# Expert rows of u and v fetched together, and finished slot by slot

## The chip, the cores and the metric

The kernel runs on the eight cores of one Trainium2 chip. Every core runs the same program on 32 of the 256 tokens, and the cores don't exchange anything. The metric is the device time of the slowest core, in microseconds, as the median of three runs.

Each core has five engines that run their own instruction streams and wait for each other on semaphores: TensorE (PE) multiplies matrices into PSUM; VectorE (DVE) and ScalarE (ACT) work on elements; GpSimd (POOL) here issues the gathers, whose row numbers lie in memory; SyncE (SP) issues the weight transfers. Sixteen transfer engines move the bytes for all of them.

## The reference

One layer of an encoder for 256 tokens of width 2048: a layer norm, one wide input product, neighbourhood attention, gated linear attention, two projections, an output product, a second norm, and then the part that matters here, a layer of many small experts ("peer"), before the last norm. With the outer loops left out:

```
q = (x @ w_q)                           # 8 heads, two halves of 128 each
sc = q . sub_keys                       # 128 keys for each half
val, idx = top_k(sc, 16)                # the 16 best of each half
cand = val[0][:, None] + val[1][None]   # 16 x 16 pairs
top_val, top_pos = top_k(cand, 16)      # the 16 best pairs: an expert is row*128 + column
gate = softmax(top_val)
hid = einsum('td,ted->te', x, u[expert])        # 128 experts for each token
w = gate * gelu(hid)
y = einsum('te,ted->td', w, v[expert])
```

There are 16,384 experts, each with one row of u and one of v, of 2048 float32 values (8 KB). A core's 32 tokens make 4096 picks; some experts are picked by more than one token of the core.

## The kernel before

**Weights.** All weights arrive in tiles of 128 x 2048 float32 (1 MB), two to a transfer, in one fixed order, `STREAM`, through a ring of ten tile places (`weight_ring`). SP issues a pair as soon as PE has used the pair five places ahead (`tile_used`). The last tiles are the sixteen of `pg` and the two of `ple`.

**Which experts.** Lines 1336 to 1380 find the picks on DVE and leave their numbers in `expert_index`: 128 partitions (four pairs of heads by 32 tokens) by 32 columns. A column is a *slot*: 128 picks, one for each partition.

**u.** POOL issues one gather for each slot (L448): row `expert_index[p, g]` of u goes to partition p. The homes of the 32 slots of u are half of `x_normed`, half of `h_features` and six tile places of the weight ring as they come free. `hidden_of(g)` (L1508), one DVE instruction over 128 x 2048, multiplies a slot by the tokens' rows (`rows`) and sums each partition to one hidden value.

**v, each expert once.** Meanwhile the kernel finds the set of distinct experts. The picks are coded as one-hot rows and columns (L1408, L1409); PE counts each expert's picks (`count_experts`), turns the codes (`turn_picks`), gives each expert that was picked a rank (`rank_experts`) and looks up the rank of every pick (`look_up`); DVE takes the ranks (`take_ranks`, L1435), and splits them into a tile and a line. `list_experts` on PE and `take_list` on DVE turn that into `expert_index_once`: 32 columns of 128 places in which each distinct expert stands once, and an empty place holds a number that is out of range, so that the gather leaves it out. These steps stand between the `hidden_of` calls of DVE, at places given by the table `beside`, and behind certain weight tiles on PE, by the table `after`.

**The second half.** When all 32 hidden values are there, ACT takes their gelu in two halves, `expert_weights` on DVE multiplies by the gate, `place_weights` on PE moves the weights to the places of the distinct experts, and then PE adds the 32 tiles of v (four matmuls of 32 x 512 each, side by side), each when it has landed (`gathered`) and before its home takes another (`rows_used`). POOL issues the v gathers (L472) behind the u gathers; from the fifth on at most a few are under way (`CLOSER`).

**The end.** DVE adds the residual, PE and ACT form the sums of the last norm, and SP stores 256 KB.

## Time and profile before

| what | before |
|---|---|
| time, median of 3 runs | 766.58 us (765.77 to 767.54) |
| profiled execution, own time | 765.42 us |
| its span, core 0, the slowest | 763.6 us |
| spans of the eight cores | 760.5 to 763.6 us |
| PE busy, share of the span | 510.7 us, 67% |
| DVE, POOL, ACT busy | 187.5, 100.1, 66.3 us |
| bytes by hardware queue and by software queue | 189.67 MB and 64.44 MB |
| read from memory | 257.92 MB, 338 GB/s over the span |

The span runs from the first to the last instruction of a core; the time of an execution is a little longer. A busy PE isn't PE at its peak. The shares are means over stages with different limits, so that what counts in a stage is which wait ends last there. In all rows a tile is named by what the program calls it; where two names share memory the row may show the other's: the codes of the picks stand under `decays` and `decay_logs`, their ranks under `picks_by_token`, the tokens' rows under `x_normed`.

### The profile page before, as it was taken

The numbers are of one execution on the slowest core, as the hardware profiler recorded it, in microseconds if no ns is written. First come the engines' busy times: TensorE is split into PE (matmuls) and PEld (weight loads), VectorE is DVE, ScalarE is ACT, GpSimd is POOL, SyncE is SP. The second block draws the span as 40 slices with busy tenths as digits, with TensorE's granted clock in tenths as the row PEclk, the third lists the DMA queues.
The fourth block names the chain that finished last, engine by engine and source line by source line (L and its number), as shares of the span: only waits on it lengthen the run. The fifth ranks groups of instructions, "written<-read, shape, count | busy, mean of one in ns | idle before, by whom it ended". The sixth has DMA issues, their size and how long they took to land.

```text
span 763.6 us, 6944 instructions; the slowest of 8 cores (760.5 to 763.6 us)
## 1 busy us (share of the span) xinstructions
PE 510.7 (67%) x3035; PEld 237.2 (31%) x3035; DVE 187.5 (25%) x355; ACT 66.3 (9%) x110; POOL 100.1 (13%) x106
## 2 busy tenths in 40 slices
PE   1999777777998689889655555765565070077665
PEld 1557444344685333222100101111033070071000
DVE  5227000003111001000000001003848999720001
ACT  2234200000020011010000000001020000010000
POOL 0000300000000000000000000000041477443330
PEclk9969989988999978777755565766576655558555
DMA  8999999999999999999999999999999999999994
GB/s 252 348 343 336 342 347 341 341 332 338 337 348 339 346 345 341 345 341 336 342 345 336 348 342 347 344 347 336 340 342 334 337 343 340 340 330 329 326 335 156
DMA packets 23138, 254.56 MB, mean 333 GB/s; under 512 B 3124, under 2 KB 3252, under 8 KB 3638
## 3 DMA queue, kind: packets, MB, share of 16 engines
q1 hardware_dynamic: 13636, 189.67, 72.9%
q0 software_dynamic: 9472, 64.44, 25.0%
q8 instruction: 24, 0.39, 0.2%
q14 instruction: 6, 0.05, 0.0%
HBM read 257.92 MB, written 0.26 MB: 338 GB/s over the span
## 4 chain that ended last, share of the span: by engine, by line
DMA 57%; PE 26%; DVE 12%; issue 2%; ACT 2%; POOL 1%; DVEq 0%; POOLq 0%; ACTq 0%
DMA weight_ring<-weights 41%; PE psum L481 25%; DMA weight_ring<-peer_v,expert_index_once 10%; DVE weight_ring L1508 3%; DMA weight_ring<-peer_u,expert_index 2%; DMA x_normed<-peer_v,expert_index_once 2%; DMA h_features<-peer_v,expert_index_once 1%; POOL weight_ring L448 1%; DMA x_normed<-x_in 1%; DVE h_features L1435 1%; DVE norm_stats L1123 1%; DVE h_features L1508 1%; DVE decays L1465 1%; DVE decay_logs L1409 1%; DVE decays L1408 1%
## 5 line engine op out<-in xcount | busy, mean ns | idle before, releaser
L481 PE MATMUL psum<-h_features,weight_ring 128*128 128x256 f32 (+1 forms) x512 | 106.4, 371 | 19.8 <-DMA weight_ring<-weights 19.8
L481 PEld LDWEIGHTS psum<-h_features,weight_ring 128*128 128x128 f32 x512 | 92.6, 210 | 42.4 <-DMA weight_ring<-weights 19.0
L481 PE MATMUL psum<-weight_ring,transposed_a 128*32 128x512 f32 x384 | 74.2, 897 | 45.3 <-DMA weight_ring<-weights 44.0
L481 PE MATMUL psum<-weight_ring,h_features 128*32 128x512 f32 (+1 forms) x640 | 68.8, 555 | 20.7 <-DMA weight_ring<-weights 20.5
L481 PE MATMUL psum<-decay_logs,decays 128*128 128x32 f32 (+2 forms) x160 | 31.3, 392 | 63.4 <-DVE decay_logs L1500 44.9
L481 PE MATMUL psum<-weight_ring,decay_logs 128*32 128x256 f32 (+1 forms) x192 | 52.5, 568 | 6.0 <-DMA weight_ring<-weights 6.0
L1508 DVE SCALAR_TENSOR_TENSOR weight_ring<-weight_ring,x_normed 128x2048 f32<-128x2048 f32 x24 | 54.3, 2287 | 6.8 <-DMA weight_ring<-peer_u,expert_index 6.7
L481 PEld LDWEIGHTS psum<-decay_logs,decays 128*128 128x128 f32 (+1 forms) x160 | 30.8, 296 | 66.0 <-issue 46.7
L481 PE MATMUL psum<-weight_ring,expert_weight_sel 128*32 128x512 f32 x192 | 37.5, 888 | 18.0 <-DMA weight_ring<-peer_v,expert_index_once 16.9
L448 POOL DMA_INDIRECT x_normed<-peer_u,expert_index x4 | 4.8, 1198 | 317.8 <-DVE expert_index L1380 316.9
L448 POOL DMA_INDIRECT weight_ring<-peer_u,expert_index x24 | 39.6, 1648 | 29.5 <-DVE weight_ring L1508 24.7
L481 PEld LDWEIGHTS psum<-weight_ring,transposed_a 128*32 128x32 f32 x384 | 11.8, 137 | 94.3 <-DMA weight_ring<-weights 63.7
L481 PE MATMUL psum<-weight_ring,transposed_b 128*32 128x512 f32 x128 | 27.2, 998 | 19.5 <-DMA weight_ring<-weights 18.8
L481 PEld LDWEIGHTS psum<-weight_ring,h_features 128*32 128x32 f32 x640 | 18.1, 116 | 55.9 <-DMA weight_ring<-weights 30.8
L472 POOL DMA_INDIRECT weight_ring<-peer_v,expert_index_once x24 | 28.4, 1183 | 38.3 <-DMA weight_ring<-peer_v,expert_index_once 18.3
L481 PEld LDWEIGHTS psum<-weight_ring,decay_logs 128*32 128x32 f32 (+1 forms) x192 | 16.5, 156 | 44.8 <-issue 38.9
L1190 DVE TENSOR_SCALAR keys_by_feature<-psum,constants 128x256 f32<-128x256 f32 (+1 forms) x8 | 2.9, 428 | 82.0 <-PE psum L481 82.0
L481 PE MATMUL psum<-weight_ring,na_out_t 128*32 128x512 f32 x64 | 14.3, 1041 | 10.8 <-DMA weight_ring<-weights 10.8
L481 PEld LDWEIGHTS psum<-weight_ring,expert_weight_sel 128*32 128x32 f32 x192 | 5.2, 132 | 49.2 <-DMA weight_ring<-peer_v,expert_index_once 43.3
L435 POOL DMA_DIRECT2D x_normed<-keys x1 | 0.5, 541 | 143.2 <-PE psum L481 143.2
L481 PE MATMUL psum<-weight_ring,decays 128*32 128x512 f32 x128 | 18.4, 701 | 0.0
L497 PE MATMUL psum<-tables,x_normed 128*128 128x128 f32 x32 | 7.3, 424 | 15.7 <-ACT x_normed L947 15.1
(258 smaller groups left out, 381.4 us busy)
## 6 DMA issues: line engine op xcount, KB each, us to landing
weight_ring<-weights SPq DMA_DIRECT2D x89, 2048.0 KB, 26.1
x_normed<-x_in SPq DMA_DIRECT2D x2, 1024.0 KB, 8.6
x_normed<-keys POOLq DMA_DIRECT2D x1, 1024.0 KB, 14.1
weight_ring<-peer_u,expert_index POOLq DMA_INDIRECT x24, 18.8
weight_ring<-peer_v,expert_index_once POOLq DMA_INDIRECT x24, 10.4
na_bias_table<-na_bias POOLq DMA_DIRECT2D x1, 320.0 KB, 10.0
decays<-w_rank SPq DMA_DIRECT2D x1, 256.0 KB, 17.0
out<-folded_tmp SPq DMA_DIRECT2D x1, 256.0 KB, 2.2
```

The lines of the kernel that those rows point to most:

```text
L435: pool.dma_start(key_t, keys).then_inc(keys_landed, 16)
L448: pool.indirect_dma_start(out=rows_slot(n), out_offset=None, in_=peer_u, in_offset=bass.IndirectOffsetOnAxis(ap=experts[:, g:g + 1], axis= ...
L472: pool.indirect_dma_start(out=rows_slot(n), out_offset=None, in_=peer_v, in_offset=bass.IndirectOffsetOnAxis(ap=experts_v[:, g:g + 1], axi ...
L481: return pe.matmul(dst, lhs, rhs, start=start, stop=stop, skip_group_check=True)
L497: ins = pe.transpose(bank(c // 2, c % 2 * T + tt * P, c % 2 * T + (tt + 1) * P), xn[:, a:a + P], ident)
L1123: ins = dve.bn_stats(ln_st[:, (tt * 4 + q) * 6:(tt * 4 + q + 1) * 6], xn[:, tt * D + q * FW:tt * D + (q + 1) * FW])
L1190: ins = dve.tensor_scalar(dst[:, fb * step:fb * step + tokens], bank(fb // 2, o, o + tokens), column(at + fb), None, ALU.add)
L1408: dve.tensor_tensor(by_token(row_of, P), along(iota_all, P), spread_by(row_p, P), ALU.is_equal)
L1409: dve.tensor_tensor(by_token(col_of, P), along(iota_all, P), spread_by(col_p, P), ALU.is_equal).then_inc(picks_coded, 1)
L1435: ins = dve.scalar_tensor_tensor(out=looked[:, at % 16 * P:(at % 16 + 1) * P], in0=bank(1 + n % 3, t * P, (t + 1) * P), scalar=1.0, in1=co ...
L1465: ins = dve.tensor_tensor(by_token(place_of, P)[:, t], along(iota_all, P)[:, t], spread_by(line_p, P)[:, t], ALU.is_equal)
L1508: dve.scalar_tensor_tensor(out=rows_slot(g), in0=rows_slot(g), scalar=1.0, in1=rows, op0=ALU.mult, op1=ALU.mult, accum_out=hidden[:, g:g + ...
```

## The change

u and v are laid side by side in one tensor, `experts_in`, so that an expert is one row of 16 KB. A slot is fetched once, u and v together, and is finished when it has landed: hidden sum, gelu, weight, addition. The set of experts that are kept apart is now only those that are picked at least twice by the 29 slots behind the first three (`PLAIN`), up to 511 of them: each is fetched once into four shared tiles. A marked pick gets a row number out of range in its own slot, and weight zero. For a shared tile, every one of its 128 experts is multiplied by all 32 tokens on PE, which needs the u half turned first.

There are 36 *units* now: own slots 0 to 11, then shared tiles and own slots in turn (S0, 12, S1, 13, S2, 14, S3), then own slots 15 to 29, 31 and 30. Seven homes of 2 MB hold them: all of `x_normed`, all of `h_features` and the five pairs of the ring. The u half of slot 31 is fetched ahead of slot 30, its v half last. The tokens' rows move to `keys_by_feature`, and the gates' norm moves behind the marks. From the diff:

```diff
-ROWS_RING = 6
+PLAIN = 3
+SHARED = 4
+SHARED_AFTER = (11, 12, 13, 14)
+LATE_V, LAST = SLOTS - 1, SLOTS - 2
+HOMES = 7
+FETCHES = ([(n, "both") for n in range(len(UNITS) - 2)] +
+           [(OWN_AT[LATE_V], "u"), (OWN_AT[LAST], "both"), (OWN_AT[LATE_V], "v")])
-CLOSER = ((14, 4), (4, 5))
+CLOSER = ((26, 3), (14, 4))
+LIST_AT = 3
...
-            for n in range(2 * SLOTS):
+            for at, (n, part) in enumerate(FETCHES):
+                kind, g = UNITS[n]
+                if n == 1:
+                    pool.wait_ge(picks_kept, 1)
+                elif 2 <= n < HOMES:
+                    pool.wait_ge(tile_used, 2 * (PAIRS - RING // 2 + n - 2) + 2)
+                elif n >= HOMES and part != "v":
+                    pool.wait_ge(rows_used, ADDED_AT[n - HOMES])
+                if (kind, g) == (OWN_TILE, PLAIN):
+                    pool.wait_ge(own_ready, 1)
+                if (kind, g) == (SHARED_TILE, 0):
+                    pool.wait_ge(shared_ready, 1)
...
+            def hidden_of_shared(n, j):
+                pe.wait_ge(gathered[n % HOMES], 16 * (n // HOMES + 1))
+                pe.wait_ge(list_taken, 1)
+                for q in range(4):
+                    if 4 * j + q >= 2:
+                        pe.wait_ge(u_taken, 4 * j + q - 1)
+                    for i in range(4):
+                        a = (4 * q + i) * P
+                        ins = pe.transpose(bank(q % 2, i * P, (i + 1) * P), of_u(n, a, a + P), ident)
+                    ins.then_inc(u_turned, 1)
+                if j > 0:
+                    pe.wait_ge(shared_gelu, j)
+                for k in range(KC):
+                    if k % 4 == 0:
+                        pe.wait_ge(u_taken, 4 * j + k // 4 + 1)
+                    ins = mm(bank(6, 0, OWN), turned_u[:, k * P:(k + 1) * P],
+                             t_a[:, k % 4 * P + k // 4 * OWN:k % 4 * P + (k // 4 + 1) * OWN], k == 0, k == KC - 1)
+                ins.then_inc(shared_hidden, 1)
+            def add_rows(n, first, last):
+                kind, g = UNITS[n]
+                if kind == OWN_TILE:
+                    pe.wait_ge(gathered[n % HOMES], 16 * (n // HOMES + 1))
+                    pe.wait_ge(weights_ready, HIDDEN_AT[g] + 1)
...
+                else:
+                    pe.wait_ge(shared_weights, g + 1)
...
-            after[AT["pg", 12]].append(count_experts)
-            after[AT["pg", 13]].append(turn_picks)
-            after[AT["pg", 14]].append(rank_experts)
-            after[AT["pg", 15]].append(look_up)
-            after[AT["ple", 1]] += [last_gains, list_experts]
+            after[AT["pg", 13]] += [turn_picks, count_experts, rank_experts, look_up]
+            after[AT["ple", 1]].append(last_gains)
...
-            place_weights()
-            pe.wait_ge(weights_ready, 2)
+            for n, (kind, g) in enumerate(UNITS):
+                if n == LIST_AT:
+                    list_experts()
+                if kind == SHARED_TILE:
+                    hidden_of_shared(n, g)
+                    continue
+                if g == LATE_V:
+                    continue
+                add_rows(n, n == 0, False)
+                if n and UNITS[n - 1][0] == SHARED_TILE:
+                    add_rows(n - 1, False, False)
+            add_rows(OWN_AT[LATE_V], False, True)
...
-                line.step(dve.tensor_scalar(held, bank(0, 0, P), 1.0, None, ALU.min))
+                line.step(dve.tensor_scalar(held, bank(0, 0, P), 1.5, None, ALU.is_gt))
...
+            def mark_shared():
+                dve.wait_ge(lookup_taken, OWN // 4)
+                line.step(dve.tensor_scalar(flag_p, rank_p, 0.5, None, ALU.is_gt))
+                line.step(dve.transpose(flags[:], flag_p))
+                dve.scalar_tensor_tensor(out=experts_own[:], in0=flags[:], scalar=4.0 * NKEYS * NKEYS, in1=experts_f[:],
+                                         op0=ALU.mult, op1=ALU.add).then_inc(own_ready, 1)
...
+            hold_experts()
+            split_ranks()
+            for n in range(OWN // 4):
+                take_ranks(n)
+            mark_shared()
+            dve.wait_ge(own_ready, 1)
+            beside = {0: [split_places, code_tiles], 1: [lambda: code_places(0)], 2: [lambda: code_places(1)],
+                      3: [residual], 4: [take_list]}
+            for i, g in enumerate(HIDDEN_ORDER):
                 hidden_of(g)
+                if i:
+                    weights_of(HIDDEN_ORDER[i - 1])
+                n = OWN_AT[g]
+                if i and UNITS[n - 1][0] == SHARED_TILE:
+                    weights_of_shared(UNITS[n - 1][1])
```

Three places of the instruction streams show what moved. First DVE behind the coding of the picks, before (`x_normed`, `h_features` and `weight_ring` are homes of u; `rows_gathered_n` says that a home has landed; `short_taken` are banks given back):

```order
L1409 TENSOR_TENSOR decay_logs<-constants,picks_by_token 128x4096
L1508 SCALAR_TENSOR_TENSOR x_normed,hidden<-x_normed 128x2048 [waits rows_gathered_0,short_taken_7,short_taken_6]
L1415 TENSOR_SCALAR rank_tables<-psum 128x128 [waits experts_counted]
L1416 TENSOR_REDUCE small<-rank_tables 128x1 [waits dve_line]
L1417 TENSOR_SCALAR rank_tables<-ones,small 128x128 [waits dve_line]
L1508 SCALAR_TENSOR_TENSOR h_features,hidden<-h_features,x_normed 128x2048 [waits rows_gathered_1]
L1422 CAST expert_ranks<-psum 128x128 [waits experts_ranked]
```

And the same place now, where L1528 takes the ranks of the picks and L1512 to L1519 split them:

```order
L1498 TENSOR_TENSOR decay_logs<-constants,picks_by_token 128x4096
L1504 TENSOR_SCALAR rank_tables<-psum 128x128 [waits experts_counted,short_taken_7,short_taken_6]
L1505 TENSOR_REDUCE small<-rank_tables 128x1 [waits dve_line]
L1506 TENSOR_SCALAR rank_tables<-ones,small 128x128 [waits dve_line]
L1512 SCALAR_TENSOR_TENSOR folded_tmp<-psum,rank_tables 128x128 [waits experts_ranked]
L1514 SCALAR_TENSOR_TENSOR folded_tmp<-folded_tmp 128x128 [waits dve_line]
L1516 CAST expert_ranks<-folded_tmp 128x128 [waits dve_line]
L1517 TENSOR_SCALAR expert_ranks<-expert_ranks 128x128 [waits dve_line]
L1518 TENSOR_SCALAR expert_ranks<-expert_ranks 128x128
L1519 CAST rank_tables<-expert_ranks 128x256 [waits dve_line]
L1528 SCALAR_TENSOR_TENSOR decays,picks_by_token<-psum,decay_logs 128x128 [waits ranks_looked_up]
```

The hidden sums have moved behind the whole chain of ranks and marks, which no longer waits for a landed slot.

Second PE, where before the weights were placed and the first tiles of v added (`expert_weight_sel` are the weights):

```order
L481 MATMUL psum<-decay_logs,decays 128x32 [waits weights_placed,light_taken_4]
L481 MATMUL psum<-decay_logs,decays 128x32 x31
L481 MATMUL psum<-weight_ring,expert_weight_sel 32x512 [waits rows_gathered_8,expert_weights_ready]
L481 MATMUL psum<-weight_ring,expert_weight_sel 32x512 x3
L481 MATMUL psum<-weight_ring,expert_weight_sel 32x512 [waits rows_gathered_9]
L481 MATMUL psum<-weight_ring,expert_weight_sel 32x512 x3
```

And now, from the last products of the first shared tile on (`decay_logs` holds its turned u, `gla_att_back` the weights of shared tiles):

```order
L534 MATMUL psum<-transposed_a,decay_logs 128x32 [waits u_taken]
L534 MATMUL psum<-transposed_a,decay_logs 128x32 x3
L534 MATMUL psum<-weight_ring,expert_weight_sel 32x512 [waits expert_weights_ready,rows_gathered_6]
L534 MATMUL psum<-weight_ring,expert_weight_sel 32x512 x3
L534 MATMUL psum<-weight_ring,gla_att_back 32x512 [waits shared_weights]
L534 MATMUL psum<-weight_ring,gla_att_back 32x512 x3
L852 MATMUL psum<-tables,x_normed 128x128 [waits u_taken,list_taken,rows_gathered_0]
L852 MATMUL psum<-tables,x_normed 128x128 x3
```

Between the products of a shared tile and the first transposes (L852) of the next stand the additions of own slot 12 and of the shared tile, which wait for DVE.

Third DVE at the same place now; the fences above have no counterpart of it in the kernel before, where the hidden sums follow one another (L1508, with other homes):

```order
L1615 SCALAR_TENSOR_TENSOR decays,hidden<-weight_ring,keys_by_feature 128x2048 [waits rows_gathered_6]
L1621 TENSOR_SCALAR expert_weight_sel<-tables,hidden,expert_gate_own 128x32 [waits gelu_done]
L1628 TENSOR_TENSOR gla_att_back<-gla_att_back,gla_att 128x32 [waits shared_gelu]
L1615 SCALAR_TENSOR_TENSOR decays,hidden<-h_features,keys_by_feature 128x2048 [waits rows_gathered_1]
L1621 TENSOR_SCALAR expert_weight_sel<-tables,hidden,expert_gate_own 128x32 [waits gelu_done]
```

The first row is the hidden sum of slot 12, the second the weights of slot 11, the third the weights of shared tile S0, the fourth the hidden sum of slot 13, and only the fifth the weights of slot 12, for which PE's addition of slot 12 waits.

## Rows read from the trace of the kernel before

**Rows 1.** The page, forty slices: busy tenths of PE, its clock, transfers.

```profile
PE   1999777777998689889655555765565070077665
...
PEclk9969989988999978777755565766576655558555
DMA  8999999999999999999999999999999999999994
GB/s 252 348 343 336 342 347 341 341 332 338 337 348 339 346 345 341 345 341 336 342 345 336 348 342 347 344 347 336 340 342 334 337 343 340 340 330 329 326 335 156
```

**Rows 2.** The page, transfer queues: packets, MB, share of sixteen engines.

```profile
q0 software_dynamic: 9472, 64.44, 25.0%
```

**Rows 3.** The page, transfers issued: line, count, KB each, us to landing.

```profile
x_normed<-keys POOLq DMA_DIRECT2D x1, 1024.0 KB, 14.1
...
na_bias_table<-na_bias POOLq DMA_DIRECT2D x1, 320.0 KB, 10.0
```

**Rows 4.** Timeline, all engines: start us, us, engine line op [idle before <-releaser].

```profile
548.75 1.01 POOL L448 DMA_INDIRECT x_normed<-peer_u,expert_index  x1 [316.88 <-DVE expert_index L1380]
...
559.79 1.94 PE L481 MATMUL psum<-weight_ring,transposed_a 128*32 128x512 f32 x8 [4.73 <-DMA weight_ring<-weights]
...
563.41 2.29 DVE L1508 SCALAR_TENSOR_TENSOR x_normed<-x_normed 128x2048 f32<-128x2048 f32 x1 [4.85 <-DMA x_normed<-peer_u,expert_index]
...
565.62 0.29 DVE L1415 TENSOR_SCALAR rank_tables<-psum 128x128 bf16<-128x128 f32 x1
...
566.84 4.03 ACT L1071 ACTIVATE keys_by_feature<-psum 128x512 bf16<-128x512 f32 x8 [23.78 <-PE psum L481]
...
578.83 2.29 DVE L1508 SCALAR_TENSOR_TENSOR weight_ring<-weight_ring,x_normed 128x2048 f32<-128x2048 f32 x1 [2.06 <-DMA weight_ring<-peer_u,expert_index]
...
588.61 2.38 PE L481 MATMUL psum<-weight_ring,p_t_own 128*32 128x512 f32 x16
...
646.53 2.29 DVE L1508 SCALAR_TENSOR_TENSOR x_normed<-x_normed 128x2048 f32<-128x2048 f32 x1 [0.21 <-DMA x_normed<-peer_u,expert_index]
```

**Rows 5.** Groups of DVE by form: out<-in (shapes) xcount | busy us, mean ns | idle before.

```profile
L1435 DVE SCALAR_TENSOR_TENSOR h_features<-psum,decay_logs 128x128 f32<-128x128 f32 x32 | 7.1, 285 | 0.0
```

**Rows 6.** Timeline of PE: transposes, counts, weight loads, additions.

```profile
15.09 3.65 PE L497 MATMUL psum<-tables,x_normed 128*128 128x128 f32 x16 [15.09 <-ACT x_normed L947]
...
204.16 0.60 PE L634 MATMUL psum<-tables,folded_tmp 128*128 128x128 f32 x4
...
216.89 2.05 PE L481 MATMUL psum<-gla_att,x_normed 128*128 128x128 f32 x16
...
561.66 3.60 PE L481 MATMUL psum<-decay_logs,decays 128*128 128x128 bf16 x32
...
673.01 13.84 PE L481 MATMUL psum<-decay_logs,decays 128*128 128x32 f32 x64 [44.91 <-DVE decay_logs L1500]
...
717.48 1.06 PE L481 MATMUL psum<-weight_ring,expert_weight_sel 128*32 128x512 f32 x8 [1.19 <-DMA weight_ring<-peer_v,expert_index_once]
...
754.97 1.93 PE L481 MATMUL psum<-weight_ring,expert_weight_sel 128*32 128x512 f32 x8 [0.27 <-DMA weight_ring<-peer_v,expert_index_once]
```

**Rows 7.** Windows: us, busy of PE, PEld, DVE, ACT, POOL, clock, DMA, GB/s.

```profile
673.00:687.00 14.00, 13.84 (x64) 13.71 (x64) 0.12 (x1) 2.52 (x3) 5.68 (x6) 0.50 0.99 333
...
692.00:698.80 6.80, 6.80 (x68) 1.93 (x64) 0.00 (x0) 0.00 (x0) 1.74 (x2) 1.00 0.99 335
...
705.70:754.00 48.30, 31.95 (x144) 3.52 (x144) 0.00 (x0) 0.00 (x0) 14.87 (x15) 0.57 0.96 322
```

**Rows 8.** Timeline of ACT and DVE behind the hidden sums.

```profile
670.92 0.22 ACT L1079 ACTIVATE hidden<-hidden 128x16 f32<-128x16 f32 x1 [45.48 <-DVE weight_ring L1508]
671.17 0.19 DVE L1498 TENSOR_TENSOR hidden<-hidden,expert_gate 128x32 f32<-128x32 f32 x1 [0.28 <-ACT hidden L1079]
```

**Rows 9.** Timeline of POOL, and the store among the issues.

```profile
699.22 0.99 POOL L472 DMA_INDIRECT weight_ring<-peer_v,expert_index_once  x1 [4.31 <-PE psum L481]
...
out<-folded_tmp SPq DMA_DIRECT2D x1, 256.0 KB, 2.2
```

299 lines of the change are left out of this document (170 added, 129 removed).

## The prediction

> **What bounds the kernel now.** I read the slices of the page first, then its queues, then the end of the timeline. The slices show the transfer engines at nine tenths or more in every slice but the first and the last, at 329 to 348 GB/s [rows 1], and TensorE (PE) mostly at five to nine tenths. So until near its end this kernel lasts as long as its bytes do, and no compute engine sets the time. The expert stage begins when GpSimd (POOL) issues the first gather at 548.75 us and lasts until the last row addition on PE, 754.97 to 756.90 [rows 4, 6]; behind it come only the closing norm and the store. A change there can act in three ways: on the bytes, on gaps between them, and on the tail after the last one.
>
> **Bytes.** The software queue moved 64.44 MB [rows 2]. Without the keys and the bias, 1.05 and 0.33 MB [rows 3], and p's 0.03 MB, that is 63.03 MB: 32 slots of 128 rows of u at 8 KB (33.55 MB), and 29.47 MB of v, 3598 distinct experts. The split after the change is not in the trace; I counted it over the picks that the reference's inputs give. The count gives the same 3598 for core 0, and for after: 384 rows in the three plain slots, 2892 single picks, 394 experts picked twice or more, so 3670 rows of 16 KB, 60.13 MB (the other cores 3652 to 3723 rows). That is 2.90 MB less. Rate: slot 2 of u had landed at 578.83 and slot 24 at 646.53 [rows 4], 22 slots of 1.049 MB in 67.70 us, 3.08 us each, 341 GB/s. The gain is 2.90 MB / 341 GB/s = **8.5 us**. Whether rows are 8 or 16 KB I count as nothing: the weight stream, in 16 KB rows, ran at the same rate [rows 1]. A unit of the 33 transfers behind the plain slots holds 3286 / 33 = 99.6 rows, 1.63 MB, **4.78 us**.
>
> **The handover from weights to gathers.** Three plain gathers, 6.29 MB or as much as six slots of before, go out at once; the fourth waits for the marks. In before the weights and six slots had landed by 578.83 + 3 x 3.08 = 588.1 (the last weights had come before 588.61, where PE takes them without a wait) [rows 4]. That is how long the transfers are covered. The marks: the pair of tiles with pg 13 arrived at 559.79; 2.3 us more is my estimate, because the first slot, 1.05 MB in 14.7 us beside the weights (a fifth of the flow) [rows 4], comes in doubled rows. Then 2 x 1.94 us of tiles, 4.0 for turning the picks (eight copies by ScalarE, ACT), 3.6 to count, thirteen small steps of 0.29 (3.8), 0.9 for the first lookup group and 7.1 for taking 32 ranks, 0.6 to mark [rows 4 to 6]: 585.9. From a wait's end to flowing bytes I take 0.99 us of POOL plus 1.4 (the store's 2.2 us less 0.8 for its 0.26 MB) [rows 9], 2.4 in all: 588.3 against 588.1, **0 us**, with ends of 0 and 6. Behind it, VectorE (DVE) and PE work off the waiting slots; the expert list, 64 weight loads of the form that took 13.84 us [rows 6], now stands between the third and the fourth addition. By the same adding up the third addition ends near 604, the fourth at 620.3, and the home that it frees gives bytes at 622.7; the units fetched by then last until 588.1 + 7 x 4.78 = 621.6. I take **1 us**, ends 0 and 3.
>
> By the Trainium skill, DMA: Bandwidth & Descriptors (Queues, rings and completion order), each transfer engine goes round robin between its queues a packet at a time. The fifth above is under an even share, so the trace bears the rule out only in part; with even shares the weights would keep half the flow instead of four fifths, and the handover would lose some 4 us, which lies inside the ends.
>
> **The shared tiles.** This is the term that decides. A home of the ring is free when PE has added its unit, and gather n waits for the addition of unit n-7. In the stretch with shared tiles PE and DVE form one closed chain, since each stands in program order: PE turns 16 blocks of u and multiplies them; ACT takes the gelu; DVE makes the shared weights, then the hidden sum of the next own slot, and only then the weights of the slot before it; PE adds that slot, then the shared tile, and only then begins the next shared tile. One such pair costs p:
> - 16 transposes: 3.65 us at 15.09, the slowest of the trace; 16 x 0.15 = 2.4 by the four at 204.16, the quickest [rows 6].
> - 16 products of 128x128 with 32 columns, each two loads: half of the 13.84 us that 64 took at a granted clock of 0.50, the 1.2 GHz level, 6.92; 2 x 2.05 = 4.1 by the sixteen at 216.89, the quickest that load as much [rows 6, 7].
> - gelu 0.22, product 0.19, hidden sum 2.29, weights 0.19, four handovers of about 0.1: 3.3 [rows 4, 8].
> - two additions: 2 x 1.94, as most of them took, or 2 x 1.06, as the one at 717.48 [rows 6].
>
> So p is 17.7 if PE stays at 1.2 GHz and 11.9 if it has 2.4 throughout. Which it will be, no row shows for this mix. Speaking for the lower: while PE loaded 128x128 weights for few columns without a pause, 673 to 687, the clock stayed at 0.50; while it added rows one unit at a time, 706 to 754, the mean was 0.57. Speaking for the upper: while it added units without a pause, 692 to 698.8, the clock stood at 1.00 [rows 7]. In a pair, additions and transposes follow each other without a gap for some 7 us, then come the loads and a pause. I take the middle, **p = 14.5**, and keep both ends.
>
> Then the dates: unit 13 lands at 588.1 + 1 + 11 x 4.78 = 641.7; its hidden sum, the weights of unit 11 and that addition take 4.5, so the first shared tile starts on PE at 646.2 and the fourth has been added at 646.2 + 4p = 704.2. Gather 25 waits for that; its bytes flow at 706.6. Without stalls unit 24 has landed at 588.1 + 1 + 22 x 4.78 = 694.3. The transfers lose **12.3 us**, in three pieces, before units 21, 23 and 25.
>
> **The tail.** In before, the last v landed at 754.97 and PE had added it by 756.90. Now the last fetch is half a unit (2.4 us); the whole unit ahead of it needs, from its landing, 2.29 + 0.22 + 0.19 + 0.3 = 3.0 us of DVE and ACT, then two additions of 1.94: PE ends 6.9 - 2.4 = 4.5 us after the last byte instead of 1.9. **2.5 us**, ends 1 (upper clock) and 3. The norm and the store behind are as before.
>
> **Sum.** -8.5 + 0 + 1 + 12.3 + 2.5 = +7.3 us on the profiled execution's own 765.42 us (span 763.6, the rest lies around it), 772.7; the median of the timed runs, 766.58, stands 1.16 above it: **773.9 us**, said as 773.5. Loads between units, the gelus of ACT and the gates' norm, now behind the marks, are hidden by the transfers' queue; if that cover is gone they cost under 2 us together.
>
> **Rivals.**
> 1. *The clock goes up and the ring never runs dry.* With p = 11.9 the fourth shared tile is added at 693.8 and bytes flow at 696.2: 1.9 lost. -8.5 + 1 + 1.9 + 1 = -4.6, **762 us**; break-even lies at p = 12.7. For it: in slices 5 to 14 PE was at six to nine tenths and its clock at eight or nine [rows 1]. Against: there the products were wide ones, here a third of the pair is loads.
> 2. *PE stays at the lower level.* p = 17.7: the fourth tile at 717.0, 25.1 lost, -8.5 + 1 + 25.1 + 3 = +20.6, **787 us**. For it: the 14 us at 673. Against: two additions and 16 transposes in a row.
> 3. *The gather stops at the handover*, because the marks come after 588.1 and the covering bytes are gone: place, POOL's wait ahead of slot 3. It costs 1 us for each microsecond of the marks behind 585.7; 5 late on top of the forecast, **779 us**; with rival 1's clock the lateness would have to pass 4.6 to make the kernel slower.
> 4. *The change saves no bytes*: only if the marked picks were fetched all the same. The v gathers of before leave repeats out by the same out-of-range index, and 29.47 MB instead of 33.55 shows that it works; under 1%.
>
> **How the numbers follow.** Forecast 0.43 (p from 13 to 16), rival 1 0.34, rival 2 0.13, rival 3 0.10. A measurement of this kernel can tell 0.2%, 1.5 us, from no change. Faster by more: rival 1 but for its edge, 0.30. Same: that edge and the forecast's lower edge, 0.11. Slower: 0.59. For eight in ten the range runs from rival 1's 762, less a microsecond, to just under rival 2's 787: 761 to 786. The likeliest case's own range is 767 to 780.
>
> **What would show it.** Right: the software queue at 60.1 MB for core 0; full slices until about 675, then dents before units 21, 23 and 25, with POOL's gathers released by PE; PE busy at a mixed clock, a shared tile starting every 13 to 16 us; a PE end about 4.5 us after the last landing. Wrong: dents near 588 (rival 3), none at all (rival 1), or a shared tile every 17 us or more (rival 2). If the time between shared tiles is as forecast and the transfers still don't pause, my account of the ring is wrong.

## The result, and the profile after

The changed kernel takes 779.1 us (median of 8 runs, 777.08 to 780.71) against 766.38 (8 runs) for the kernel before: a ratio of **1.0159, 95% interval 1.0141 to 1.0177**, 12.2 us slower by the ratio. The forecast was 773.5 us, with 761 to 786 as the range and 767 to 780 for the likeliest case. The direction held, and in the main the mechanism: the ring of homes runs dry while the shared tiles hold the additions up. But 12.2 us came where 7.3 had been summed, and the steps on the handover, on the flow and on how the ring is freed missed.

The page of the changed kernel (core 5, the slowest now): the slices and the software queue, which answer to [rows 1, 2].

```profile
span 776.8 us, 7375 instructions; the slowest of 8 cores (768.6 to 776.8 us)
DMA  9999999999999999999999999999988999778993
GB/s 287 340 340 339 343 348 344 337 338 339 343 346 343 346 343 343 343 331 339 342 344 343 345 347 343 345 345 332 345 303 270 329 307 338 278 264 270 323 323 138
q0 software_dynamic: 5584, 62.41, 24.0%
```

The bytes fell as counted: 62.41 MB less the 1.41 of keys, bias and p are 61.0 MB, the 3723 rows of this core. But where the kernel before kept its transfers busy from the second slice to the last but one, three places are thin now (dents, in what follows): slices 30 and 31 (303 and 270 GB/s), 33 (307), and 35 to 37 (278, 264, 270).

Core 0 by stretches (us; busy time of PE, PEld, DVE, ACT, POOL; granted clock; share of the transfer engines; GB/s) shows what the three are:

```profile
575.00:590.00 15.00, 8.66 (x69) 3.32 (x67) 14.45 (x65) 2.29 (x4) 5.05 (x4) 0.84 0.84 280
590.00:610.00 20.00, 14.62 (x70) 11.13 (x67) 11.12 (x13) 0.61 (x3) 5.97 (x3) 0.50 0.99 331
610.00:625.00 15.00, 11.16 (x51) 4.14 (x55) 11.63 (x20) 0.81 (x4) 6.59 (x3) 0.53 0.77 281
660.00:710.00 50.00, 35.72 (x236) 20.39 (x228) 17.53 (x24) 8.53 (x23) 11.03 (x9) 0.77 0.74 263
```

The first is the handover, the third the expert list, the fourth the shared tiles; the second lies between the first two. Who waited for whom stands in POOL's timeline of the same core:

```profile
580.15 0.98 POOL L525 DMA_INDIRECT weight_ring<-experts_in,expert_index_own  x1 [24.34 <-DVE expert_index_own L1538]
...
615.85 2.05 POOL L525 DMA_INDIRECT weight_ring<-experts_in,expert_index_own  x1 [14.02 <-PE psum L534]
...
662.84 0.99 POOL L525 DMA_INDIRECT weight_ring<-experts_in,expert_index_own  x1 [12.54 <-PE psum L534]
...
675.48 0.99 POOL L525 DMA_INDIRECT x_normed<-experts_in,expert_index_own  x1 [10.36 <-PE psum L534]
...
688.40 0.99 POOL L525 DMA_INDIRECT weight_ring<-experts_in,expert_index_own  x1 [10.64 <-PE psum L534]
...
701.58 0.99 POOL L525 DMA_INDIRECT weight_ring<-experts_in,expert_index_own  x1 [10.89 <-PE psum L534]
```

The gather at 580.15 waits for the marks; the one at 615.85 for the fourth addition, behind the list; those at 662.84, 675.48, 688.40 and 701.58, 13 us apart, are units 19, 21, 23 and 25, and each waits for the addition of a shared tile. For the last three that was forecast. A dent before unit 19 was not; on core 0 it is the smallest of the four, but clear (share of the transfer engines 0.50, then 0.69 in the next 2.5 us):

```profile
662.50:665.00 2.50, 2.19 (x20) 1.88 (x18) 0.00 (x0) 2.04 (x4) 1.86 (x2) 1.00 0.50 203
```

On PE the chain reads so (same core; first the list, then the addition ahead of the first shared tile, one pair of own slot and shared tile, the next pair's beginning, and at the end the last addition):

```profile
599.33 13.83 PE L534 MATMUL psum<-decay_logs,decays 128*128 128x12 f32 x64
...
646.46 1.94 PE L534 MATMUL psum<-weight_ring,expert_weight_sel 128*32 128x512 f32 x8 [9.71 <-DVE expert_weight_sel L1621]
648.33 3.46 PE L852 MATMUL psum<-tables,weight_ring 128*128 128x128 f32 x16
651.63 4.03 PE L534 MATMUL psum<-transposed_a,decay_logs 128*128 128x32 f32 x32
658.69 1.93 PE L534 MATMUL psum<-weight_ring,expert_weight_sel 128*32 128x512 f32 x8 [3.03 <-DVE expert_weight_sel L1621]
660.37 1.65 PE L534 MATMUL psum<-weight_ring,gla_att_back 128*32 128x512 f32 x8
661.95 1.09 PE L852 MATMUL psum<-tables,x_normed 128*128 128x128 f32 x8
...
763.86 1.96 PE L534 MATMUL psum<-weight_ring,expert_weight_sel 128*32 128x512 f32 x8
```

The addition at 646.46 waits 9.71 us for weights that DVE makes only behind the hidden sum of the next own slot, so the first shared tile begins no earlier than 648.33. Four pairs take from there to 700.77, 13.1 us each (13.3 on core 5).

For the whole account I took, for every core and stretch, the time lost against a flow of 341 GB/s (length less length x GB/s / 341, from rows like those above), and the mean over eight cores. The last two columns are kernels of the next section. The kernel before has one trace, taken beside the changed kernel, so that a loss in us of a later group may hold a part that is its chip's own.

| stretch, us | before | changed | weights_first | split_list |
|---|---|---|---|---|
| 575 to 590, handover | 0.2 | 2.8 | 2.1 | 0.0 |
| 590 to 610 | 0.2 | 1.0 | 1.1 | 0.2 |
| 610 to 625, list | 0.2 | 2.0 | 2.3 | -0.2 |
| 625 to 660 | 0.2 | 1.3 | 0.8 | 0.1 |
| 660 to 710, shared tiles | 1.1 | 11.1 | 1.0 | 0.3 |
| 710 to 740 | 0.7 | 1.5 | 1.1 | 0.8 |

The changed kernel loses 17.1 us more than the one before. The tail adds 1.8 (from the last landing to PE's end 3.8 us on the mean of six cores, 2.0 on core 0 before). The bytes give 7.8 back (63.14 MB on the mean of the cores before, 60.48 now, the software queue of each core less the 1.41 MB, at 341 GB/s). That makes +11.1, and the mean of the eight spans rose by 11.1, from 762.0 to 773.1; so close a match is partly luck, since one GB/s over the 545 us ahead of the table is already 1.6 us. The slowest core, which the time follows, lies 3.7 us over the mean in this execution, 1.6 in that of the kernel before.

### The profile page after: what moved, and what is told of

It reads as the page before. It is cut to its first block, busy times and chain, and to the rows that moved or that the text cites. A ratio compares the mean times of both kernels' runs of the same rounds, so it can differ in the third digit from the quotient of the medians.

```text
span 776.8 us, 7375 instructions; the slowest of 8 cores (768.6 to 776.8 us)
## 1 busy us (share of the span) xinstructions
PE 524.5 (68%) x3195; PEld 246.9 (32%) x3195; DVE 193.7 (25%) x403; ACT 81.2 (10%) x159; POOL 80.6 (10%) x79
## 3 DMA queue, kind: packets, MB, share of 16 engines
q0 software_dynamic: 5584, 62.41, 24.0%
## 4 chain that ended last, share of the span: by engine, by line
DMA 60%; PE 28%; DVE 8%; issue 2%; ACT 2%; POOL 0%; POOLq 0%; DVEq 0%; ACTq 0%
DMA weight_ring<-weights 50%; PE psum L534 27%; DMA weight_ring<-experts_in,expert_index_own 6%; DVE decays L1615 2%; DMA h_features<-experts_in,expert_index_own 2%; DMA x_normed<-experts_in,expert_index_own 1%; PE psum L852 1%; DVE decays L1528 1%; DMA x_normed<-x_in 1%; DVE norm_stats L1206 1%; DVE weight_ring L1615 1%; ACT h_features L1032 0%; POOL weight_ring L525 0%; ACT decay_logs L1150 0%; DVE expert_weight_sel L1621 0%
## 5 line engine op out<-in xcount | busy, mean ns | idle before, releaser
L534 PE MATMUL psum<-h_features,weight_ring 128*128 128x256 f32 (+1 forms) x512 | 110.3, 381 | 17.9 <-DMA weight_ring<-weights 17.9
L534 PEld LDWEIGHTS psum<-h_features,weight_ring 128*128 128x128 f32 x512 | 95.7, 217 | 41.6 <-DMA weight_ring<-weights 19.1
L534 PE MATMUL psum<-weight_ring,decay_logs 128*32 128x256 f32 (+1 forms) x192 | 44.9, 505 | 12.2 <-DMA weight_ring<-weights 12.2
L1615 DVE SCALAR_TENSOR_TENSOR decays<-weight_ring,keys_by_feature 128x2048 f32<-128x2048 f32 x19 | 43.5, 2290 | 31.6 <-DMA weight_ring<-experts_in,expert_index_own 31.6
L525 POOL DMA_INDIRECT weight_ring<-experts_in,expert_index_own x20 | 34.7, 1734 | 96.8 <-PE psum L534 52.4
L534 PEld LDWEIGHTS psum<-weight_ring,transposed_a 128*32 128x32 f32 x384 | 11.9, 136 | 99.2 <-DMA weight_ring<-weights 69.8
L534 PE MATMUL psum<-weight_ring,na_out_t 128*32 128x512 f32 x64 | 13.1, 962 | 11.6 <-DMA weight_ring<-weights 11.6
L1158 ACT ACTIVATE hidden<-hidden 128x1 f32<-128x1 f32 x32 | 6.5, 202 | 118.1 <-DVE decays L1615 98.5
L534 PEld LDWEIGHTS psum<-weight_ring,transposed_b 128*32 128x32 f32 x128 | 4.7, 150 | 40.3 <-DMA weight_ring<-weights 29.5
L534 PE MATMUL psum<-x_normed,expert_weight_sel 128*32 128x512 f32 x40 | 8.8, 966 | 12.8 <-DVE expert_weight_sel L1621 12.8
L534 PEld LDWEIGHTS psum<-decay_logs,decays 128*128 128x128 f32 (+1 forms) x96 | 15.6, 254 | 1.7 <-issue 1.7
L534 PE MATMUL psum<-decay_logs,decays 128*128 128x12 f32 (+1 forms) x96 | 15.8, 319 | 0.0
```

What stands on the lines that cost most here:

```text
L525: pool.indirect_dma_start(out=dst, out_offset=None, in_=src, in_offset=bass.IndirectOffsetOnAxis(ap=index, axis=0), bounds_check=(1 if par ...
L534: return pe.matmul(dst, lhs, rhs, start=start, stop=stop, skip_group_check=True)
L1158: act.activation(hidden[:, SLOTS + g:SLOTS + g + 1], hidden[:, g:g + 1], ACT.Gelu).then_inc(gelu_done, 1)
L1615: dve.scalar_tensor_tensor(out=kept, in0=of_u(n), scalar=1.0, in1=rows, op0=ALU.mult, op1=ALU.mult, accum_out=hidden[:, g:g + 1]).then_inc ...
```

## The experiments

All ratios are to the kernel before on the same chip. The chips differ by up to 12 us in absolute time (that kernel took 763.67, 775.63, 766.24 and 767.79 us beside the four groups), so only ratios are compared between groups; 0.001 is 0.77 us. The changed kernel itself was not timed beside these four groups.

**Are the shared tiles what empties the ring?** Three kernels.

weights_first, on DVE, in the stretch of shared tiles only (indices of own slots in order):

```diff
-                if i:
+                if i and not 12 <= i <= 16:
                     weights_of(HIDDEN_ORDER[i - 1])
+                if 11 <= i <= 15:
+                    weights_of(g)
```

> Only in the stretch with shared tiles, VectorE makes the weights of an own slot straight after its hidden sum, and not after the hidden sum of the next slot. Nothing is left out. Theory 1: the 3.03 us that TensorE waits in each pair between the products and the addition of the own slot go; a pair takes 13.1 - 2.5 = 10 to 11 us, under the 12.7 from which the ring keeps up, and the time falls to 767 to 769 us. Rival, the pair is set by TensorE's own work or by the landing of the slots: a pair stays at 12.5 to 13.3 us and the time at 777 to 780 us.

Measured: ratio 1.0022 (1.0005 to 1.0039); 10.5 us of the 12.2 came back with no work removed. Core 0's PE, the start of the first shared tile, then one pair and the start of the next, and the stretch of the dents:

```profile
636.09 1.09 PE L852 MATMUL psum<-tables,weight_ring 128*128 128x128 f32 x8 [0.24 <-DMA weight_ring<-experts_in,expert_index_shared]
...
658.61 1.35 PE L852 MATMUL psum<-tables,weight_ring 128*128 128x128 f32 x8
...
661.25 3.66 PE L534 MATMUL psum<-transposed_a,decay_logs 128*128 128x32 f32 x32
666.39 1.93 PE L534 MATMUL psum<-weight_ring,expert_weight_sel 128*32 128x512 f32 x8 [1.48 <-DVE expert_weight_sel L1621]
668.07 1.73 PE L534 MATMUL psum<-weight_ring,gla_att_back 128*32 128x512 f32 x8
669.72 1.09 PE L852 MATMUL psum<-tables,weight_ring 128*128 128x128 f32 x8
```
```profile
660.00:710.00 50.00, 28.75 (x168) 12.52 (x168) 24.63 (x29) 6.07 (x19) 20.96 (x11) 0.66 0.96 337
```

The wait for DVE falls from 3.03 to 1.48 us (0.81 to 1.99 in the others), the pair to 11 (four in 43.9 us here), the share in the stretch rises from 0.74 to 0.96. A second thing moved that the expectation doesn't name: own slot 11 has its weights at once too, so that the first shared tile begins at 636.09 us instead of 648.33 (9 to 18 us earlier on the eight cores). By the dates of the prediction either would have been nearly enough: the fourth tile's home gives bytes at 648.33 + 43.9 + 2.4 = 694.6 with the shorter pairs alone, at 636.09 + 52.4 + 2.4 = 690.9 with the earlier start alone, and the transfers need it at 694.3. This run doesn't tell the two apart.

quarter_shared:

```diff
-                for q in range(4):
+                for q in range(1):
...
-                for k in range(KC):
+                for k in range(4):
```

> The hidden sum of a shared tile takes only its first 512 of 2048 features (4 of 16 transposes, 4 of 16 products), so the shared experts' part of the output is left incomplete; everything else stays. Theory 1: a pair falls by three quarters of 7.0 us, to about 8 us, the dents go, 767 to 769 us. Rival, the dents have another cause: 777 to 781 us. If it ends clearly below the spread kernel, the products cost something beside the ring too.

Measured: 1.0022 (1.0005 to 1.0038), the same as weights_first, though it drops three quarters of the work that weights_first does in full. Here DVE keeps the order of the changed kernel, and the first shared tile begins as late as there (642 to 651 us on the eight cores). The pairs take 10.4 us on core 0 (four in 41.7) and not the 8 expected, since PE then waits up to 4.90 us for DVE. So shorter pairs alone are enough, and once the ring doesn't run dry, PE's work on shared tiles costs nothing; what cost was how long a pair held the additions up. The earlier start alone wasn't tried.

spread:

```diff
-SHARED_AFTER = (11, 12, 13, 14)
+SHARED_AFTER = (11, 14, 17, 20)
```

> The shared tiles come after own slots 11, 14, 17 and 20 instead of 11 to 14; the work and the bytes are the same. Theory 1, the ring waits for the pair chain: three own units now lie between two shared tiles, some 19 us of transfers against 13.1 us for the pair and 2 x 2.4 us for two more own slots, so the ring does not run dry, the dents between 660 and 710 us go (10 to 13 us of transfer time in the cores of the changed kernel), and the time falls from 779 to 767 to 769 us. Rival, the dents come from how gathers are paced (each waits for the landing of the one four before it) or from marked rows that are skipped: same pacing and same rows, so the dents move or stay and the time stays at 777 to 781 us. Second rival, the lost time is partly given back by faster packets while other cores stand: then less than 8 us come back, 771 or more.

Measured: 1.0060 (1.0043 to 1.0076): 7.6 us back, less than theory 1 said. The second rival's number fits, but its reason is too small: from 660 to 710 us the engines of the changed kernel are idle for 11.6 us by their share and the flow loses 11.1, so that faster packets gave back 0.5. Dents were still there. POOL on core 1, the addition on PE ahead of the first shared tile, and the slices of 5 us that go with the two waits:

```profile
662.68 0.99 POOL L525 DMA_INDIRECT weight_ring<-experts_in,expert_index_own  x1 [11.76 <-PE psum L534]
...
683.99 2.83 POOL L525 DMA_INDIRECT weight_ring<-experts_in,expert_index_own  x1 [13.00 <-PE psum L534]
```
```profile
646.13 1.94 PE L534 MATMUL psum<-weight_ring,expert_weight_sel 128*32 128x512 f32 x8 [9.38 <-DVE expert_weight_sel L1621]
```
```profile
660.00:665.00 5.00, 2.72 (x20) 0.58 (x12) 1.03 (x4) 0.20 (x1) 1.98 (x2) 0.84 0.54 220
685.00:690.00 5.00, 3.37 (x28) 2.25 (x28) 1.18 (x3) 1.67 (x4) 3.80 (x3) 0.95 0.55 161
```

So a balance of rates (some 19 us of transfers against one pair and two more own slots, as expected for spread) is not the whole rule. From the end of the addition at 646.13 to the end of the first shared tile's, 13.8 us pass on PE, with one addition in them, and 14.0 around the second shared tile; each is followed by a dent although slack comes behind it. Ahead of the first one the wait of 9.38 us had held the additions up already; how much of that dent is its part was not measured. The list, 13.8 us in front of the fourth addition, is a piece of the same kind.

**What is the rest?** weights_first still lost 2.1 us at the handover, 2.3 at the list, and the tail. The three kernels that follow are built on it.

plain_4:

```diff
-PLAIN = 3
+PLAIN = 4
```

> The weights_first kernel with four plain slots instead of three: 2.1 MB more are asked for before the marks are there; 24 rows more on core 0 (21 to 30 on the others), 0.4 MB or 1.2 us. Theory: the dent between 575 and 590 us (share of the transfers 0.74 to 0.97 there, 1 to 4 us) was the wait for the marks, since the covering bytes had gone some 5 us earlier than I had read; it goes, and the time falls by 0 to 3 us against weights_first. Rival: the dent stays, since the fourth gather comes late too or the marks come later; then 1 to 2 us slower than weights_first.

Measured: 0.9992 (0.9965 to 1.0018); against weights_first, on another chip, the intervals overlap, and the time alone decides nothing. The rows do (core 0):

```profile
575.00:590.00 15.00, 8.26 (x87) 6.01 (x91) 12.48 (x86) 3.60 (x5) 2.40 (x2) 0.82 0.94 325
...
610.00:625.00 15.00, 12.62 (x60) 10.47 (x64) 4.66 (x11) 0.20 (x1) 2.05 (x1) 0.50 0.66 247
```

The handover's dent is gone (mean loss 0.4 us; unpaced and list_8, with three plain slots on the same chip, lost 1.9 and 2.9), and the list's has grown from 2.3 to 3.5: bytes that arrive without a gap meet an addition that is no earlier. One dent had hidden part of the next.

list_8 (take_list on DVE moves along, behind hidden sum 10):

```diff
-SHARED_AFTER = (11, 12, 13, 14)
+SHARED_AFTER = (14, 15, 16, 17)
-LIST_AT = 3
+LIST_AT = 8
```

> The weights_first kernel with the expert list behind the eighth addition instead of the third, and the shared tiles behind own slots 14 to 17 instead of 11 to 14. Theory: the dent between 605 and 625 us (share 0.71 to 0.91, 2 to 4 us) is the list on TensorE ahead of the fourth addition, for which the gather of unit 10 waits; eight additions later the ring is full and covers its 13.8 us; the dent goes and the time falls by 2 to 4 us, to a ratio of 0.997 to 0.9995 of before. Rival: the dent moves with the list, since VectorE stands in the same chain; the time stays within 1 us of weights_first.

Measured: 1.0009 (0.9982 to 1.0035), an interval that holds both expectations. From 610 to 625 us the loss fell from 2.3 to 0.2 on the mean; the share on core 0 is 0.99 there. But a smaller dent went along with the list, as the rival said: from 635 to 650 us the share is 0.84 to 0.95 on the mean of the cores, where weights_first has 0.99 to 1.00. And the chip of this group had a longer handover (2.9 us lost, 2.1 in weights_first's group), so the time doesn't tell the two expectations apart.

three_edits, plain_4 and list_8 together, and the end:

```diff
-           [(OWN_AT[LATE_V], "u"), (OWN_AT[LAST], "both"), (OWN_AT[LATE_V], "v")])
+           [(OWN_AT[LATE_V], "u"), (OWN_AT[LAST], "u"), (OWN_AT[LAST], "v"), (OWN_AT[LATE_V], "v")])
...
```

> plain_4 and list_8 together, and the end cut finer: the u halves of slots 31 and 30 come first, then the v half of slot 30 and last the v half of slot 31, so that behind the last byte only one addition is left (the distance from the last landing to the end of TensorE's additions was 3.3 to 4.3 us in the changed kernel, 1.9 in the one before). If the three losses are separate, it gains 0 to 3 us, 2 to 4 us and 1.5 to 2 us against weights_first: a ratio of 0.991 to 0.997 of before. Rival: the losses share one cause or the cores give back to each other what one of them saves, and it is no faster than the best of the two alone.

Measured: 0.9962 (0.9934 to 0.999), faster than the kernel before, near the upper edge of what was expected. The end is as it was before the change (core 6 of three_edits): the last addition starts when its bytes have landed.

```profile
756.00 1.93 PE L538 MATMUL psum<-x_normed,expert_weight_sel 128*32 128x512 f32 x8 [0.84 <-DMA x_normed<-experts_in,expert_index_halves]
758.37 1.94 PE L538 MATMUL psum<-weight_ring,expert_weight_sel 128*32 128x512 f32 x8 [0.44 <-DMA weight_ring<-experts_in,expert_index_halves]
```

**Why is the flow low where no engine stands still?** Behind the dents the changed kernel moves 317 to 331 GB/s from 590 to 610 us at a share of 0.98 to 1.01, where the kernel before moves 330 to 342. I first blamed the rows that are skipped.

all_rows:

```diff
-                dve.scalar_tensor_tensor(out=experts_own[:], in0=flags[:], scalar=4.0 * NKEYS * NKEYS, in1=experts_f[:],
+                dve.scalar_tensor_tensor(out=experts_own[:], in0=flags[:], scalar=0.0, in1=experts_f[:],
...
```

> The marks are multiplied by zero before they reach the row numbers, so that no row of an own slot is skipped: every own unit brings 128 rows (core 0: 4490 rows instead of 3670, 73.6 MB). It is a probe of the transfer rate, not of the time. Theory S, skipped rows slow the flow: between 590 and 610 us and between 625 and 660 us the flow comes back to the 338 to 342 GB/s that the kernel before had there. Theory R, rows of 16 KB or the gathers' order slow it: it stays at 318 to 331 GB/s as in the changed kernel. Time: 13.4 MB more are 39 to 41 us, less 8 to 10 us of dents, since a unit of 2.1 MB then takes 6.2 us and two of them 12.4: 808 to 812 us.

Measured: 794.54 us in its one run, 13 and more under what was expected, and 31 over the kernel before, which is what its 10.5 MB more than that kernel's cost at 341 GB/s. Core 0:

```profile
590.00:610.00 20.00, 15.65 (x72) 12.31 (x72) 9.94 (x12) 0.61 (x3) 5.97 (x3) 0.50 1.00 325
610.00:625.00 15.00, 9.17 (x46) 2.96 (x49) 11.24 (x19) 0.81 (x4) 7.51 (x3) 0.61 0.99 343
625.00:660.00 35.00, 13.16 (x69) 4.76 (x62) 10.06 (x12) 2.96 (x7) 9.98 (x6) 0.54 1.00 350
```

From 625 to 660 the flow is back, as theory S says; from 590 to 610 it is not, though nothing is skipped. What differs is the dent ahead: here the handover still has its dent, and the list has none any more, since full units (2.10 MB at 341 GB/s) last 6.1 us instead of 4.8.

unpaced (on weights_first):

```diff
-CLOSER = ((26, 3), (14, 4))
+CLOSER = ()
```

> The weights_first kernel without the waits that hold a gather back until the one three or four ahead of it has landed. It asks why the flow was 331 GB/s between 625 and 660 us with marked rows skipped and 345 with none skipped. Theory S, each skipped row costs the transfer engine that takes it a little time: the flow in that stretch stays at 328 to 336 GB/s. Rival, fewer bytes are under way when the units are smaller: with more gathers under way it rises to 342 or more, and the time falls by 2 to 4 us against weights_first (ratio 1.0022 to before). Under theory S the time stays within 2 us of it.

Measured: 0.9995 (0.9968 to 1.0022), 2 us under weights_first, with intervals that overlap. Core 0:

```profile
625.00:660.00 35.00, 23.92 (x160) 12.76 (x160) 14.11 (x21) 5.95 (x16) 11.62 (x9) 0.74 0.98 325
660.00:710.00 50.00, 30.55 (x184) 13.72 (x184) 20.27 (x25) 6.13 (x18) 14.77 (x10) 0.67 0.99 340
```

Both answers fall: with rows skipped and more gathers under way, the flow is low on the mean from 625 to 660 and 340 after it. Theory S can't be, nor is the number under way enough. What fits the runs is the dent ahead. In steps of 5 us, on the mean of the eight cores, the changed kernel moves 311, 311, 329 and 343 GB/s from 590 to 610 us at shares of 0.99 to 1.01, and 322, 320, 316 and 342 from 630 to 650 behind the list's dent: the flow is low for some 15 to 20 us behind a dent and whole again after that. Why, these runs don't show. The next group shows the same stretch without a dent.

later_tiles and later_unpaced (three_edits with the shared tiles further back, the second also unpaced):

```diff
-SHARED_AFTER = (14, 15, 16, 17)
+SHARED_AFTER = (17, 18, 19, 20)
```

> The three_edits kernel with the shared tiles behind own slots 17 to 20 instead of 14 to 17. In three_edits the list was ready near 648 us and the gather of the first shared tile had to wait for it (the flow's share was 0.81 to 0.94 in five cores between 625 and 660 us, a mean loss of 2.2 us). Theory: with three more own slots ahead of it that gather no longer waits; the dent goes and the time falls from a ratio of 0.996 to 0.992 to 0.995 of before. Rival: the flow there was low because of the additions behind the list, which come late whatever is fetched next; the dent stays, the ratio too.

> The later_tiles kernel without the waits that hold a gather back until an earlier one has landed. In the unpaced kernel the transfers stood still for 0.3 us of the 80 between 660 and 740 us on the mean of the cores twice over, against 2.1 and 1.1 us in weights_first with these waits. Theory: 1 to 2.5 us come back, a ratio 0.001 to 0.003 under that of later_tiles. Rival: what is asked for earlier only lands later, and the last slots' landings spread further; the same ratio within 0.001, or a worse one.

Measured: 0.9968 (0.9958 to 0.9978) and 0.997 (0.9957 to 0.9982). Neither gained on three_edits; in both the rival was right for the time. Without the pacing the loss from 660 to 740 us fell from 3.1 to 0.3, and the mean span of the cores from 759.1 to 758.1 over ten runs each, but not the slowest core's. Core 1 of later_tiles:

```profile
590.00:610.00 20.00, 8.52 (x40) 0.92 (x32) 15.78 (x17) 0.81 (x4) 8.85 (x6) 0.51 1.00 347
...
625.00:660.00 35.00, 24.21 (x117) 14.53 (x117) 18.85 (x29) 1.42 (x7) 13.34 (x6) 0.56 0.92 324
```

With no dent at the handover the flow from 590 to 610 is 335 to 347 GB/s over the eight cores (343 or more on five), with marked rows skipped. What is left between 625 and 660 (2.5 and 1.9 us lost) is no longer the first shared tile; POOL of later_unpaced, core 0, waits there for the addition behind the list (13.2 to 14.7 us on the eight cores):

```profile
636.54 2.05 POOL L529 DMA_INDIRECT h_features<-experts_in,expert_index_own  x1 [14.65 <-PE psum L538]
```

So the list itself was left.

split_list (later_unpaced with the list in two halves) and split_first (and every weight straight behind its hidden sum):

```diff
-LIST_AT = 8
+LIST_AT = (8, 11)
```

> The later_unpaced kernel with the expert list in two halves, one behind the eighth addition and one behind the eleventh (its 64 loads stood in one piece of 13.8 us behind the eighth). Theory: the dent that was left there between 625 and 660 us (flow 303 to 345 GB/s, idle 2.1 us on the mean of the cores) is the list in front of the ninth addition, for which the gather of unit 15 waits; in two halves of 6.9 us the ring covers each, the dent falls under 0.7 us, the flow there is 336 or more, with marked rows skipped as before, and the time falls from a ratio of 0.997 to 0.994 to 0.996. Rival: the transfer engines have drifted apart after the handover, so that the quickest run dry whatever the list does; the dent and the ratio stay.

> The split_list kernel with the weights of every own slot straight behind its hidden sum, not only in the stretch with shared tiles: each addition comes some 5 us earlier after the landing, since it no longer waits for the next slot to land, and each home is free as much earlier; VectorE waits some 0.5 us per slot for the gelu while it works off the slots behind the handover. If homes still come free too late somewhere, the idle time of the transfers from 625 to 740 us falls below that of split_list and the ratio by 0.001 to 0.003; rival, once the list is in halves the ring has depth enough, and the ratio is that of split_list within 0.001.

Measured: split_list **0.9957 (0.9941 to 0.9972)**, 764.38 us against 767.79; split_first 0.997 (0.9957 to 0.9984). Core 0 of split_list:

```profile
627.78 7.00 PE L538 MATMUL psum<-decay_logs,decays 128*128 128x12 f32 x32
...
641.28 7.00 PE L538 MATMUL psum<-decay_logs,decays 128*128 128x12 f32 x32
```
```profile
637.47 2.43 POOL L529 DMA_INDIRECT h_features<-experts_in,expert_index_own  x1 [7.82 <-PE psum L538]
...
652.24 0.99 POOL L529 DMA_INDIRECT weight_ring<-experts_in,expert_index_shared  x1 [9.09 <-PE psum L538]
```
```profile
625.00:660.00 35.00, 26.41 (x120) 15.52 (x120) 19.65 (x31) 1.62 (x8) 12.02 (x8) 0.55 0.99 342
```

Two pieces of 7.0 us with additions between them leave no dent (0.1 us lost, as the table shows), one of 13.8 does, with the same 64 loads; that shows the cause of this dent. The time lies in the range expected, though its interval overlaps that of later_unpaced. split_first is no faster (0.0013 above split_list, with intervals that overlap), as its rival said: the ring has depth enough then. Split_list keeps about 3.3 us of the 7.8 that the bytes are worth. The mean span of its cores is 4.4 us under that of the kernel before (758.9 and 763.4 over all runs), but its slowest core lies 3.8 us over the mean, there 2.6. The fourth plain slot takes 1.2 back; from the last landing to PE's end four of its cores take 3.6 to 4.1 us against 2.0 on every core of later_tiles, which paces its last gathers. A paced end under split_list wasn't tried.

## Why the prediction was right, and where it wasn't

- **What bounds it, and the bytes.** Right: 61.0 MB on core 5, 60.13 on core 0, worth 8.5 us there. But I followed core 0 alone, and it saves more than most. Core 5 reads 3723 rows and saves 2.45 MB, 7.2 us; the mean is 7.8. Nor had the sum a term for the slowest core's lead over the mean, 2.1 us more than before in the two profiled executions. A slip without weight: the slices of [rows 1] go down to 326 GB/s, not 329.
- **Row size at nothing.** Right where the flow is undisturbed: 335 to 347 GB/s in 16 KB rows (later_tiles), 330 to 342 in 8 KB rows before. The lower flow behind each dent, 0.8 us behind the handover and 1.1 behind the list (part of it idle time), was in no step, nor were 0.8 from 710 to 740 us.
- **The handover.** Missed: 0 said, 2.6 measured, inside the ends of 0 and 6. The failing step is the date 588.1 to which the transfers were covered. I took it from when slot 5 would have *landed* in the kernel before; by then part of slots 6 to 8 had been moved as well, since many gathers were under way: by the packets of its trace, core 0's software queue had moved 7.9 MB at 588.1, and the 6.29 MB of six slots at 583.4 already. In the changed kernel the share falls to 0.88 from 575 to 580 on core 0, and to 0.20 from 580 to 585 on core 5. That the marks came 3 to 8 us sooner than my 585.9 (POOL goes on at 578.3 to 583.2) hid about half of the error (588.3 less 583.4 would be 4.9 us); the count took 1.95 us at 2.4 GHz where [rows 6] had 3.60. Rival 3 had named this place. Its 779 us are the measured time only by coincidence: its price was 5 us or more, and the rest of the difference lies in other terms.
- **The list.** 1 said with ends 0 and 3, 1.8 measured, and the 1.1 behind it. Place and releaser were right: POOL waited 14.02 us for the fourth addition.
- **The shared tiles.** The dents came before units 21, 23 and 25, and a small one before unit 19, with p between the ends: 13.1 to 13.3 for 14.5 (the middle of the two ends is 14.8). The products took 3.66 to 4.03 us, the quickest under my lower bound of 4.1 from [rows 6, 7]; the granted clock was 0.77 on the mean of the stretch and 1.00 in the row from 662.50. The additions stayed near 1.94, PE's wait for DVE was 3.03 where 3.3 stood for DVE's part. The loss was 10.0 for 12.3, and that they lie so near is in part luck: with the measured p the sum gives 646.2 + 4 x 13.1 + 2.4 - 694.3 = 6.7. The start was 2.1 us later than its 646.2, which makes 8.8; the other 1.2 no row divides. The 12.7 was misread later: it is the p at which the whole change costs nothing. The ring keeps up, by the same dates, at p = 11.4 or less, and the 11 of weights_first lies under both. What the dates leave out is the single piece: spread, with slack behind each pair, kept dents of its own.
- **The tail.** 2.5 said, 1.8 measured; the edit of three_edits takes it away, which bears out its cause.
- **Rival 1** fell by its second half: the mean granted clock from 660 to 710 us rose from 0.64 to 0.77 on core 0, but p stayed above 11.9 and the ring ran dry. **Rival 2** fell: p never reached 17. **Rival 4** fell by the software queue's bytes.

On the queues the Trainium skill, DMA: Bandwidth & Descriptors (Queues, rings and completion order), says that an engine takes its queues in turn, a packet at a time. The first plain slot lands 17.7 us after its issue for 2.1 MB beside the weights, 119 GB/s or 0.35 of the flow; before it was 14.7 us for 1.05 MB [rows 4], 0.21. If a row is one packet, turns by packet beside weights in 16 KB rows would give 0.50 and 0.33 by my estimate. The trace agrees in the order, not in the size: both shares lie about a third lower.

## What to carry to other kernels

Where a ring of buffers feeds the transfers, look for the longest single piece of work that stands in front of a release in program order, not only for the mean rate of release: a list of 13.8 us in one piece emptied the ring, in two pieces of 7.0 it did not, with the same work. A fetch that is halved in number of steps but finished slot by slot moves the release onto the compute chain, so look at that chain first: here it was enough to make each weight before the next slot's sum, or to shorten the pairs, and to cut the list. And a landing date under several transfers is not a count of the bytes moved so far.

## What was new about the hardware

- Behind a pause of the gathers the flow was lower for the next 15 to 20 us with the engines shown as busy: 317 to 331 GB/s from 590 to 610 us in the changed kernel, against 335 to 347 there in later_tiles, where no pause came before. It was so with skipped rows and without (all_rows, 317 to 334), and with more gathers under way (unpaced, 302 to 323). Its cause is open.
- Skipped rows cost no flow that shows: 335 to 351 GB/s with more than a fifth of the rows skipped (later_tiles, 590 to 625 us, all cores).
- A gather's issue on POOL took 4.19 us instead of 1.05 while DVE worked on 128x4096 elements:

```profile
545.94 1.05 POOL L525 DMA_INDIRECT x_normed<-experts_in,expert_index  x1 [316.05 <-DVE picks_by_token L1492]
546.19 4.42 DVE L1496 TENSOR_TENSOR decays<-constants,picks_by_token 128x4096 bf16<-128x4096 f32 x1
547.30 4.19 POOL L525 DMA_INDIRECT h_features<-experts_in,expert_index  x1 [0.30 <-issue]
```

The issue ends 0.88 us behind the DVE instruction (551.49 against 550.61), about the 0.98 that one takes alone, as if it had stood still until then; the issue at 545.94, begun ahead of the DVE instruction, took its 1.05 us beside it. Why the one holds the other up no run here shows. It cost nothing in this kernel, since the weights still flowed (348 GB/s on core 0 from 545 to 575 us).
